# The later 256 tokens as one product of 512 columns in a float32 transformer trunk

## What was changed

High and low data now lie in one tensor, and for tokens 384 to 639 one matmul of 512 columns multiplies the high weight by both. The high result stays in place, the low one lands in the 256 columns behind it. In the up projection ScalarE copies the low result to SBUF and VectorE adds it to the high one before the taps; in the output and down projections VectorE adds it to the residual in an additional operation. The modulation unit of an up tile moves from behind the low part of the weights to behind the new addition, ahead of the outer taps; ScalarE makes the high part of the next weights between its copy and the middle tap. The first four up tiles of a layer, and the last two tiles ahead of each norm, stay as they were.

```diff
+            def linear_two(n, s, nk, parts, wait_k=None, order=None):
+                pe.wait_ge(s_wlo, n + 1)
...
+                    for r in range(2):
+                        pe.matmul(lin[s][:, 0:EDGE], w_hi[:, s, k, :], parts[:, r, k, 0:EDGE], start=first and r == 0,
+                                  stop=False)
+                    pe.matmul(both[s], w_hi[:, s, k, :], parts[:, :, k, EDGE:T], start=first, stop=False)
+                    for a, e in HALVES:
+                        ins = pe.matmul(lin[s][:, a:e], w_lo[:, s, k, :], parts[:, 0, k, a:e], start=False, stop=last)
+                ins.then_inc(s_lin, 1)
```

ScalarE, up iteration:

```diff
                             act_e.wait_ge(s_lin, 2 * j + (base + s + 1))
+                            if in_two(g, j):
+                                if not first_two(L, g, j):
+                                    act_e.wait_ge(s_low, n_two(L, g, j, s) - 1)
+                                act_e.activation(low_part[:, s, :], late_low[s], ACT.Copy).then_inc(s_lowc, 1)
+                                if isinstance(nxt, int):
+                                    hi(nxt + s, s, nk)
+                                else:
+                                    hi_at(base + 2, j, s, nk)
+                                act_e.wait_ge(s_low, n_two(L, g, j, s) + 1)
```

VectorE, up iteration and residual:

```diff
                         for s in range(2):
+                            if in_two(g, j):
+                                dve.wait_ge(s_lowc, n_two(L, g, j, s) + 1)
+                                dve.tensor_tensor(lin[s][:, EDGE:T], lin[s][:, EDGE:T], low_part[:, s, :], ALU.add).then_inc(s_low, 1)
+                            mod_unit_at(chunk, 2 * j + (s - 2 * j0), s, j - j0, isinstance(j, int) and j == j0 and s == 0)
                             dve.wait_ge(s_ctr, 2 * n + s + 1)
...
                                 lo(2 * j + (base + 2 + s), s, nk)
-                            mod_unit_at(chunk, 2 * j + (s - 2 * j0), s, j - j0, isinstance(j, int) and j == j0 and s == 0)
...
                 dve.wait_ge(s_lin, N + 1)
+                at = n_xlow(L, g, m)
+                dve.scalar_tensor_tensor(out=x[:, m, EDGE:T], in0=late_low[s], scalar=mod[:, L, ch, 1, m:m + 1],
+                                         in1=x[:, m, EDGE:T], op0=ALU.mult, op1=ALU.add).then_inc(s_xlow, 1)
```

More of the change, by code:

```diff
@@ L89, in build @@
     HALVES = ((0, EDGE), (EDGE, T))
+    LATE = T - EDGE
     A_LO, A_HI = EDGE, T
@@ L190, in build @@
         with ExitStack() as inputs:
-            in_hi = sb("in_hi", [P, NK, T], F32R, at=inputs)
-            in_lo = sb("in_lo", [P, NK, T], F32R, at=inputs)
+            in_parts = sb("in_parts", [P, 2, NK, T], F32R, at=inputs)
+            in_hi, in_lo = in_parts[:, 0, :, :], in_parts[:, 1, :, :]
             with ExitStack() as own:
@@ L228, in build @@
                 conv = sb("conv", [P, 2, T], at=own)
-                act_hi = sb("act_hi", [P, FG, T], F32R, at=own)
-                act_lo = sb("act_lo", [P, FG, T], F32R, at=own)
+                act_parts = sb("act_parts", [P, 2, FG, T], F32R, at=own)
+                act_hi, act_lo = act_parts[:, 0, :, :], act_parts[:, 1, :, :]
                 silu_a = sb("silu_a", [P, T], at=own)
-                w_own_up = [act_lo[:, :, :].rearrange("p g t -> p (g t)")[:, T + i * NK * P:T + (i + 1) * NK * P]
+                low_part = sb("low_part", [P, 2, LATE], at=own)
+                w_own_up = [act_lo.rearrange("p g t -> p (g t)")[:, T + i * NK * P:T + (i + 1) * NK * P]
                             .rearrange("p (k n) -> p k n", k=NK) for i in range(6)]
@@ L244, in build @@
         lin = [pair[i][:, LIN0:LIN0 + T] for i in range(4)]
+        both = [pair[i][:, LIN0 + EDGE:LIN0 + EDGE + 2 * LATE].rearrange("p (r t) -> p r t", r=2) for i in range(2)]
+        late_low = [pair[i][:, LIN0 + T:LIN0 + T + LATE] for i in range(2)]
         MODP = 832
@@ L268, in build @@
         s_lin, s_free = sem("lin_done"), sem("lin_free")
+        s_lowc, s_low, s_xlow = sem("late_low_copied"), sem("late_low_added"), sem("x_late_low_added")
         s_gain, s_mfirst = sem("gain_ready"), sem("first_used")
@@ L364, in up_result, with in_two, n_two, first_two @@
             return lin[2 + s if g == 0 and isinstance(j, int) and j == 1 else s]
+        def in_two(g, j):
+            return g > 0 or not isinstance(j, int) or j >= 2
+        def n_two(L, g, j, s):
+            return 2 * j + (L * 2 * (2 * FG - 2) + (2 * (FG - 2) if g > 0 else -4) + s)
+        def first_two(L, g, j):
+            return L + g == 0 and isinstance(j, int) and j == 2
+        def n_xlow(L, g, m):
+            return L * (3 * NK - 4) + (m if g is None else NK - 2 + g * NK + m)
         def e_of(n):
@@ L936, in up_iter @@
                                              scale=v(L, V_TAP[1], s * NF + g * FG + j)).then_inc(s_ctr, 1)
[L937 to L941, removed]
+                            if not in_two(g, j) and j > 0:
+                                hi(nxt + s, s, nk)
                         act_e.wait_ge(s_tap, 8 * n + 4)
@@ L945, in up_iter @@
                         act_e.activation(silu_a[:, :], conv[:, 0, :], ACT.Silu).then_inc(s_silu, 1)
-                    up_iter(0, tile_up(L, g) + 2, NK)
-                    up_iter(1, tile_up(L, g) + 4, NK)
-                    with act_e.Fori(2, FG - 1) as j:
+                    for j in range(3):
+                        up_iter(j, tile_up(L, g) + 2 * j + 2, NK)
+                    with act_e.Fori(3, FG - 1) as j:
                         up_iter(j, None, NK)
@@ L1177, in residual_b, with residual @@
                 ins.then_inc(s_xupd, 1)
-            def residual(N, s, L, ch, m):
+            def residual(N, s, L, ch, m, g=None):
                 dve.wait_ge(s_lin, N + 1)
+                at = n_xlow(L, g, m)
+                dve.scalar_tensor_tensor(out=x[:, m, EDGE:T], in0=late_low[s], scalar=mod[:, L, ch, 1, m:m + 1],
+                                         in1=x[:, m, EDGE:T], op0=ALU.mult, op1=ALU.add).then_inc(s_xlow, 1)
                 for ci, a, b in SEG:
+                    if ci == 1:
+                        dve.wait_ge(s_xlow, at + 1)
                     ins = dve.scalar_tensor_tensor(out=x[:, m, a:b], in0=lin[s][:, a:b],
@@ L1416, in _ @@
                     for m in range(NK - 2 if g == NG - 1 else NK):
-                        residual(down + m, m % 2, L, 5, m)
+                        residual(down + m, m % 2, L, 5, m, g)
                         if down + m + 2 < DEPTH * PER_LAYER:
@@ L1470, in split_matmul @@
                 return ins
+            def linear_two(n, s, nk, parts, wait_k=None, order=None):
+                pe.wait_ge(s_wlo, n + 1)
+                order = list(order or range(nk))
+                for k in order:
+                    if wait_k is not None:
+                        wait_k(k)
+                    first, last = k == order[0], k == order[-1]
+                    for r in range(2):
[5 more added lines that the diff above has]
+                ins.then_inc(s_lin, 1)
             def linear(n, s, nk, rhs_hi, rhs_lo, dst=None, wait_k=None, order=None):
@@ L1959, in _ @@
                         pe.wait_ge(s_xupd, upd_out(L) + m - 1)
-                    linear(tile_out(L) + m, m % 2, NK, in_hi, in_lo, wait_k=out_wait if m == 0 else None,
-                           order=range(NQ) if m == 1 else out_order)
+                    linear_two(tile_out(L) + m, m % 2, NK, in_parts, wait_k=out_wait if m == 0 else None,
+                               order=range(NQ) if m == 1 else out_order)
                 last_two(2 * L + 1, tile_out(L) + N_OUT - 2, upd_out(L), NK, in_hi, in_lo, out_order, 4 if L == 0 else None)
@@ L1970, in up_iter @@
                             pe.wait_ge(s_tap, 8 * j + (8 * (L * NG + g) * FG - 4 + 4 * s))
-                            linear(2 * j + (base + s), s, NK, in_hi, in_lo)
+                            linear_two(2 * j + (base + s), s, NK, in_parts)
                     if g == 0:
@@ L1977, in _ @@
                             pe.wait_ge(s_xupd, upd_down(L, g - 1) + NK - 1 + s)
-                            linear(base + s, s, NK, in_hi, in_lo)
+                            linear_two(base + s, s, NK, in_parts)
                         up_iter(1)
@@ L1996, in _ @@
                             pe.wait_ge(s_xupd, upd_down(L, g) + m - 1)
-                        linear(down + m, m % 2, FG, act_hi, act_lo,
-                               wait_k=(lambda k: pe.wait_ge(s_alo, done + k + 1)) if m == 0 else None)
+                        linear_two(down + m, m % 2, FG, act_parts,
+                                   wait_k=(lambda k: pe.wait_ge(s_alo, done + k + 1)) if m == 0 else None)
                         if last and m >= 2:
```

## The computation

```python
D_MODEL, D_FF, DEPTH, CONV_WIDTH = 1024, 2816, 2, 3

def conv_ffn(h, w_up, conv_w, conv_b, w_down):
    z = h @ w_up
    zp = jnp.pad(z, ((0, 0), (1, 1), (0, 0)))
    z = zp[:, :-2] * conv_w[0] + zp[:, 1:-1] * conv_w[1] + zp[:, 2:] * conv_w[2] + conv_b
    a, g = jnp.split(z, 2, axis=-1)
    return (jax.nn.silu(a) * g) @ w_down

def trunk_layer(x, cond, ctx_k, ctx_v, p):
    sh1, sc1, gt1, sh2, sc2, gt2 = modulation(cond, p['w_mod'], p['b_mod'])
    h = rms_norm(x, p['norm1_g']) * (1.0 + sc1) + sh1
    ...
    mix = jnp.concatenate([attn, pooled.astype(attn.dtype)], axis=-1) @ p['w_out']
    x = x + gt1 * mix
    h2 = rms_norm(x, p['norm2_g']) * (1.0 + sc2) + sh2
    x = x + gt2 * conv_ffn(h2, p['w_up'], p['conv_w'], p['conv_b'], p['w_down'])
    return x, new_k, new_v
```

## The kernel as it stood

| What | Value |
| --- | --- |
| time, median of three | 1441.02 us |
| span of the profiled execution | 1439.4 us |
| TensorE busy (matmuls) | 1407.3 us, 98% |
| VectorE busy | 903.1 us, 63% |
| ScalarE busy | 534.1 us, 37% |
| GpSimd busy | 400.5 us, 28% |
| VectorE busy, 480 to 620 us | 99.07 of 140 us |
| GpSimd in one up iteration: product, high part, low part | 519.75 to 526.41 us |
| one modulation unit of VectorE at 520.72 us / at 556.26 us | 4.26 us / 2.47 us |
| longest wait of TensorE for the low weights (w_lo) | 1.1 us |
| granted clock of TensorE | 1.00 in nearly all stretches |

### Its profile

How to read it: one execution, slowest core, us unless ns; L and a number is a source line. 1 busy time by engine, 2 the same in 40 slices (tenths; PEclk the granted TensorE clock), 3 DMA queues, 4 the chain that set the end, 5 groups by cost and what they waited for, 6 DMA issues and landing times.

```text
span 1439.4 us, 25053 instructions
## 1 busy us (share of the span) xinstructions
PE 1407.3 (98%) x9905; PEld 1353.2 (94%) x9905; DVE 903.1 (63%) x1429; ACT 534.1 (37%) x798; POOL 400.5 (28%) x273
## 2 busy tenths in 40 slices
PE   6999999999999999999999999999999999999997
PEld 4888889999999999999999977999999999999997
DVE  4448869897966478785775787369744323444333
ACT  5436862533231123232242587344233112232322
POOL 0264002153440033433205800214433101323321
PEclk9999999999999999999999999999999999999999
DMA  9752005253535334335423200224323312222321
GB/s 315 248 178 80 1 2 161 81 166 106 164 121 162 94 117 145 120 120 153 120 58 86 63 1 2 59 89 132 104 79 90 87 57 67 73 73 73 101 61 74
DMA packets 198158, 147.05 MB, mean 102 GB/s; under 512 B 4400, under 2 KB 187448, under 8 KB 197048
## 3 DMA queue, kind: packets, MB, share of 16 engines
q1 hardware_dynamic: 196592, 144.27, 32.8%
q10 hardware_dynamic: 1480, 1.57, 0.3%
HBM read 142.94 MB, written 2.88 MB: 101 GB/s over the span
## 4 chain that ended last, share of the span: by engine, by line
PE 87%; DVE 7%; ACT 2%; issue 2%; SPq 1%; DMA 1%; DVEq 0%; ACTq 0%
PE pair L1468 68%; PE pair L1484 7%; PE pair L1865 3%; PE pair L1910 3%; PE pair L1879 2%; DVE mod_acc L1050 1%; DVE in_lo L1116 1%; DVE norm_t L1106 1%; SPq L414 1%; DVE conv L1390 1%; DMA w_first<-in_w_mod_dram 1%; DVE w_lo L1027 1%; DVE small L1328 1%; PE pair L1768 1%; PE pair L1720 1%
## 5 line engine op out<-in xcount | busy, mean ns | idle before, releaser
L1468 PE MATMUL pair<-in_hi,w_hi 128*128 128x384 f32 x1728 | 396.1, 310 | 0.2
L1468 PE MATMUL pair<-in_lo,w_hi 128*128 128x384 f32 x1728 | 394.7, 309 | 0.0
L1468 PE MATMUL pair<-in_hi,w_lo 128*128 128x384 f32 x1728 | 392.7, 308 | 0.0
L1390 DVE SCALAR_TENSOR_TENSOR conv<-pair,vec,conv 128x127 f32<-128x127 f32 x352 | 168.7, 541 | 193.4 <-ACT conv L935 192.9
L1468 PEld LDWEIGHTS pair<-in_hi,w_hi 128*128 128x128 f32 x1728 | 265.4, 189 | 5.6 <-issue 2.2
L1468 PEld LDWEIGHTS pair<-in_lo,w_hi 128*128 128x128 f32 x1728 | 265.6, 189 | 0.0
L1468 PEld LDWEIGHTS pair<-in_hi,w_lo 128*128 128x128 f32 x1728 | 263.6, 188 | 0.0
L636 POOL TENSOR_TENSOR silu_a<-silu_a,conv 128x640 f32<-128x640 f32 x44 | 113.0, 2567 | 534.2 <-DVE conv L1390 534.2
L935 ACT ACTIVATE conv<-pair,vec 128x640 f32<-128x640 f32 x88 | 77.8, 886 | 407.5 <-PE pair L1468 405.3
L1027 DVE TENSOR_TENSOR w_lo<-w_raw,w_hi 128x1024 fp32r<-128x1024 f32 (+1 forms) x148 | 195.7, 1322 | 38.4 <-ACT w_hi L658 37.9
L658 ACT ACTIVATE w_hi<-w_raw 128x1024 fp32r<-128x1024 f32 (+1 forms) x82 | 96.9, 1182 | 287.1 <-PE pair L1468 270.5
(11 more groups left out here) (205 smaller groups left out, 1775.5 us busy)
## 6 DMA issues: line engine op xcount, KB each, us to landing
w_raw<-in_w_up_dram SPq DMA_DIRECT2D x88, 512.0 KB, 3.8
mod_raw<-in_w_mod_dram SPq DMA_DIRECT2D x64, 512.0 KB, 4.4
w_raw<-in_w_down_dram SPq DMA_DIRECT2D x32, 704.0 KB, 4.6
w_raw<-in_w_in_dram SPq DMA_DIRECT2D x20, 512.0 KB, 4.2
w_first<-in_w_mod_dram SPq DMA_DIRECT2D x16, 512.0 KB, 8.8
w_raw<-in_w_out_dram SPq DMA_DIRECT2D x16, 512.0 KB, 4.1
mod_raw<-in_w_mod_dram SPq DMA_DIRECT2D x4, 1024.0 KB, 5.1
mod_acc<-in_w_mod_dram SPq DMA_DIRECT2D x4, 1024.0 KB, 5.0
```

Source lines behind the costliest of these rows:

```text
L1390: ins = dve.scalar_tensor_tensor(out=conv[:, s, d0:d1], in0=up_result(g, j, s)[:, d0 + sh:d1 + sh], scalar=v(L, V_TAP[t], s * NF + g * FG ...
L1468: ins = pe.matmul(dst[:, a:e], w[:, s, k, :], rhs[:, kk, a:e], start=first and r == 0, stop=last and r == 2)
```

## Measured

New time over old: 1.0388, so slower.

The changed kernel takes 1498.51 us (median of four runs, 1494.62 to 1498.72) against 1442.05 us (four runs of the kernel before). The ratio is 1.0388, with a 95% interval of 1.0375 to 1.0400. The span of the profiled execution is 1496.6 us against 1439.4, and its mean granted clock 0.987 against 0.998.

What follows compares the result with a forecast made beforehand. TensorE, busy for 98% of the span, was taken to bound the kernel where the change acts. The sum was 1441 - 14 + 19, about 1445 us, in a range of 1431 to 1451 us.

Steps and rivals of the forecast that it cites:

- 19 us of it: Whole kernel: the loss set against the gain, from waits for low weights and VectorE's additional operation, 19 us.
- a gain of 14: Output, up and down projections: 1044 k steps with five matmuls in place of six save about 14 us.
- a chain of 8.1 to 8.4 us with a wait of 1.4 us once per iteration: Up projection: first-place copy, addition, unit, taps and low weights outlast 6.9 us, so TensorE waits about 1.4 us.
- The count of thirteen such units: Up projection: thirteen iterations have a full unit in the first place and the new form.
- the 18 us of the sum: Up projection: TensorE's waits of about 1.4 us in thirteen iterations cost 18 us.
- 13 ns per k step, 14 us: Changed k steps: some 13 ns of each matmul don't depend on columns; one matmul fewer saves that, about 14 us.
- 1 us in the first layer's output projection: First layer's output projection: VectorE's additional operation may cost 1 us more.
- The strongest case for the other side: Up projection: GpSimd finishes early, unit about 3 us, wait 0.3 us, time about 1431 us; faster by over 0.2%: 0.30.

## Looking back

### Why the prediction missed, step by step

The main cause of the 56 us is VectorE's chain between a finished up tile and the next low weights, in the iterations that also carry a unit of the modulation sums. The change puts ScalarE's copy, an addition and the unit ahead of the taps, and the unit's rows are requested too late for that place. Iterations with a full unit went from 14.1 to 16.8 us, those of the last layer's second group, which has no unit, from 14.1 to 14.0. With the rows requested ahead of the weights and all else as changed the kernel took 1463.9 us; with the unit's passes cut to 64 of 1024 columns as well, 1445.6 us. So 34.6 us belong to the late rows (about 15 us of it, by the profiled executions, is the low clock behind the longer waits), 18.4 us to the unit's own length in the chain, and about 4.7 us to the rest of the change (1445.6 against the 1440.9 us that the kernel before took beside it, 1.2 us less than beside the changed kernel, so the three parts add up to a little more than the 56).

**The direction was right, the size not.** I gave 1445 us with 1451 as the upper end, and slower at a chance of 0.52; it is 1498.5. The new order of VectorE's work was read correctly as a loss, but the forecast set 19 us of it against a gain of 14, and both numbers were wrong.

**The step that failed: a chain of 8.1 to 8.4 us with a wait of 1.4 us once per iteration.** This chain runs from a finished up tile to the next low weights. It was added up from ScalarE's copy, the addition, the unit, the taps and the low weights, as if the unit could start at once. It left out what the unit itself waits for. The diff doesn't touch SyncE's program, and there the requests for a unit's rows stand behind two weight requests that each wait for low weights. VectorE waited 3.6 us in the iteration at 551 us, and 37.9 us in thirteen units. The count of thirteen such units was right. The mechanism that I did forecast is real as well, at about half its size: with the rows requested ahead of the weights TensorE waits for low weights in eleven iterations of the forecast kind, 0.6 to 1.2 us each and 9.7 us together, against 1.4 us in thirteen. A chain there took 7.5 us from the start of the copy to the end of the low weights (copy 0.38, addition 0.43, unit 3.8, taps 1.91, low weights 1.20). Cutting the passes short removes 18.4 us of time, as much as the 18 us of the sum, but that agreement is in part luck: it includes two waits of 2.25 us behind the first four up tiles of a layer, where the unit moved too and the sum had nothing.

**A term that was missing: the clock.** Behind a wait of 3.0 us TensorE ran about 3.4 us at a granted clock of 0.50, the lower of its two levels (1.2 GHz), and lost 1.7 us by it. That happened after nine of its waits for low weights; two others of 2.4 and 3.3 us had no such drop. Over the span the low clock costs 16.6 us more than before. With the rows requested ahead of the weights no wait for low weights is longer than 2.25 us, and the mean clock of the profiled execution is 0.999. The Trainium skill ("TensorE: Matmul & The Clock Gate", section "What's actually happening") calls the throttled state the default and says that activity releases it; the trace agrees, with 0.50 behind a wait and 1.00 after further work.

**The gain was mis-sized: 13 ns per k step, 14 us.** It was taken from the starts of matmuls of 256 and 384 columns (0.120 and 0.173 us), with a fixed part of 13 ns each, and a matmul of 512 columns was given 0.227 us. It takes about 0.233 us, by the k step (one step over 128 input features): an up tile of eight steps takes 6.99 us against 7.04, so 6 to 7 ns a step, 7 us in all at best. And in part of the kernel it isn't there: in the changed kernel the tiles of the last layer's first group take 7.04 us. The two runs of 256 that the matmul reads aren't the reason: with the unit put back behind the low weights the tiles of the last layer's second group took 7.04 us, and reading one unbroken run of 512 there left them at that. The Trainium skill ("TensorE: Matmul & The Clock Gate", section "Wait — 56ns, not 53.3ns?") has a fixed 2.5 ns per matmul at the full clock; by that the estimate is 2.6 us for 1044 steps. The trace shows more than that per matmul here (0.120 us for 256 columns, where the columns alone take 0.107), and a gain between none and 7 us.

**A smaller miss: what the additional operations cost where there is no unit.** I allowed 1 us in the first layer's output projection, and VectorE's cycle of residual, low weights and two units grew from 8.14 to 8.55 us there, about 2 us by its end. But each of the four down projections also starts 1.2 to 1.3 us late, behind GpSimd, 5.0 us together, which no term had. Without the units' cost the forecast stood 13 us below the kernel before; with the rows requested early and the modulation passes cut short the kernel was 4.7 us above it. So this and the mis-sized gain are some 18 us of the miss, and the late rows 34.6 us.

**Was the unit's new place the mistake?** Beside the copy and the addition neither place of the unit is good. With the unit put back behind the low weights the kernel still took 1493.1 us: VectorE then ends the unit at 562.65 us, adds, and waits 1.07 us for ScalarE's tap, and its work of an iteration comes to 15.5 us against 14.0 of matmuls. With the passes cut to 64 columns the same order took 1445.0 us. Moving the unit ahead in the kernel before, without anything else, took 1478.3 us. Of the kernel with the unit put back I had expected 1436 to 1442 us and was wrong: the busy share of VectorE, 71% from 480 to 620 us, hid that iterations with a unit had only about 1.5 us of 14.1 free, and the added round trip between ScalarE and VectorE takes more. I also overlooked that VectorE sums up a set of units behind the last of them (2.31 us): five of TensorE's waits there are 3.6 to 3.7 us long, 18.0 of its 32.9 us.

**The strongest case for the other side** was that GpSimd's work would be over before the moved unit ran, and the wait would shrink to 0.3 us, for 1431 us. GpSimd was indeed over, and the unit took 2.48 us; but only because VectorE had waited for its rows, which cost more than the overlap.

### What to carry to other kernels

When a piece of work is moved forward on an engine, follow its inputs back through the queue that requests them: a transfer that had a whole tile's time in the old place may be requested only after the new place is due. Add up the engine that feeds the bottleneck for the fullest iteration and not over a stretch, with each round trip to another engine as idle time unless there is other work to fill it. And give a wait of TensorE of 2 to 4 us a price for the slow clock that may follow it: here mostly 1.7 us more, after nine of eleven such waits in the changed kernel.

### What the runs showed of the hardware that I had not expected

A stage of up tiles runs at 6.99 or at 7.04 us a tile, steadily, with the same matmuls and a granted clock of 1.00: the last layer's second group took 6.99 in the changed kernel, in the one with early requests and in the two whose modulation passes were cut to 64 columns, but 7.04 in the one that only put the unit back behind the low weights. That group has no units, so its instructions are the same in all of these. The later half of the last layer's first group ran at 6.99 in the kernel with the unit put back and at 7.04 in the others. The cause wasn't found. It is worth about 1 us a group, which is all that the change gained where it gained anything.

Two passes of 64 columns took 0.47 us at 548.42 us and 1.75 us at 541.38 us, in the kernel with early requests and passes cut to 64 columns; the slow ones fell beside GpSimd's low part of the product (541.27 to 542.84 us), the fast ones into a time when it was idle. Full passes took 2.47 and up to 4.26 us, with GpSimd at work beside the long ones (519.75 to 526.41 us in the kernel before). The Trainium skill ("Trainium Architecture — The Big Picture", section "What this means for kernel authors") says that the port pair that VectorE and GpSimd share is held exclusively; two passes of 64 columns that take 1.3 us longer together fit that, though the trace doesn't tell waiting from computing. The four taps of a tile, which read PSUM, took 1.91 to 1.92 us in all rows shown here.
